# Expert grids built in pairs at every second row, in one PSUM bank spread by one operation

**Profiler page.** The page is one execution under the profiler, slowest core; times in us unless marked ns, Lnnn a source line. Parts: engine busy times, 40 slices in busy tenths (PEclk is TensorE's granted clock), DMA queues, the critical chain, the costliest instruction groups (busy, mean ns, idle before and its releaser), DMA issues.

```text
span 1740.9 us, 32150 instructions
## 1 busy us (share of the span) xinstructions
PE 1651.7 (95%) x12786; PEld 1506.7 (87%) x12786; DVE 895.1 (51%) x1888; ACT 917.8 (53%) x1541; POOL 1193.6 (69%) x500
## 2 busy tenths in 40 slices
PE   6988999999999999999999999888999998989997
PEld 6976999999999998777788888667999986789997
DVE  6978446991266665788611115866220067652101
ACT  5576655444543435555566665565553446655532
POOL 4552777888777777777788887115888861168885
PEclk9999999999999999999999999999999999999999
DMA  6432555655555555555566664513656654145663
GB/s 209 159 103 68 184 166 172 182 183 181 174 166 167 163 169 165 164 169 166 182 193 193 193 194 144 178 46 116 179 184 183 187 153 157 50 133 183 185 190 110
DMA packets 79604, 280.43 MB, mean 161 GB/s; under 512 B 8672, under 2 KB 9440, under 8 KB 79200
## 3 DMA queue, kind: packets, MB, share of 16 engines
q1 hardware_dynamic: 79456, 278.38, 51.8%
HBM read 277.30 MB, written 1.05 MB: 160 GB/s over the span
## 4 chain that ended last, share of the span: by engine, by line
PE 63%; issue 4%; DVE 3%; POOL 2%; ACT 1%; POOLq 0%; DVEq 0%; ACTq 0%
PE ps L2627 14%; PE ps L2008 12%; PE ps L2306 10%; PE ps L2634 7%; PE ps L2605 4%; PE ps L2606 3%; PE ps L2610 3%; POOL wl L199 2%; PE ps L2064 1%; PE ps L2591 1%; PE ps L371 1%; PE ps L2593 1%; PE ps L2130 1%; DVE small L390 1%; PE ps L2069 1%
## 5 line engine op out<-in xcount | busy, mean ns | idle before, releaser
L199 POOL TENSOR_TENSOR wl<-slots,wh 128x1024 fp32r<-128x1024 f32 x236 | 569.7, 2417 | 377.9 <-ACT wh L184 370.8
L2413 POOL TENSOR_TENSOR wl<-slots,wh 128x1024 fp32r<-128x1024 f32 x256 | 619.1, 2420 | 153.5 <-ACT wh L2353 151.4
L2353 ACT ACTIVATE wh<-slots 128x1024 fp32r<-128x1024 f32 x256 | 271.3, 1060 | 378.9 <-issue 244.9
L184 ACT ACTIVATE wh<-slots 128x1024 fp32r<-128x1024 f32 x236 | 249.4, 1060 | 263.5 <-PE ps L2306 105.5
L2605 PE MATMUL ps<-xh,wh 128*128 128x256 f32 x1024 | 255.6, 287 | 0.9 <-ACT small L2392 0.9
L2606 PE MATMUL ps<-xl,wh 128*128 128x256 f32 x1024 | 250.4, 282 | 0.0
L2605 PEld LDWEIGHTS ps<-xh,wh 128*128 128x128 f32 x1024 | 195.5, 191 | 1.2 <-ACT small L2392 1.1
L2606 PEld LDWEIGHTS ps<-xl,wh 128*128 128x128 f32 x1024 | 195.9, 191 | 0.0
L2627 PE MATMUL ps<-wh,xh 128*128 128x512 f32 x508 | 162.1, 400 | 2.8 <-DVE xl L2539 2.8
L2627 PE MATMUL ps<-wh,xl 128*128 128x512 f32 x508 | 157.7, 392 | 0.0
L2610 PE MATMUL ps<-xh,wl 128*128 128x256 f32 x1024 | 143.6, 283 | 0.6 <-POOL wl L2413 0.6
(11 more groups left out here) (383 smaller groups left out, 3140.5 us busy)
## 6 DMA issues: line engine op xcount, KB each, us to landing
slots<-w SPq DMA_DIRECT2D x260, 512.0 KB, 3.6
slots<-wu SPq DMA_DIRECT2D x128, 512.0 KB, 3.5
slots<-wv SPq DMA_DIRECT2D x128, 512.0 KB, 3.5
arena<-bias SPq DMA_DIRECT2D x1, 2048.0 KB, 8.1
h<-xT SPq DMA_DIRECT2D x2, 512.0 KB, 5.4
arena<-keys SPq DMA_DIRECT2D x1, 1024.0 KB, 5.7
yT<-y_out SPq DMA_DIRECT2D x2, 512.0 KB, 2.7
layer<-consts SPq DMA_DIRECT2D x1, 800.0 KB, 5.3
```

What stands on the lines that cost most here:

```text
L184: act.activation(self.hi[:, n % 2, :], self.slots[:, u % SLOTS, :], ACT.Copy).then_inc(self.rounded, 1)
L199: pool.tensor_tensor(self.lo[:, n % 2, :], self.slots[:, self.order[n] % SLOTS, :], self.hi[:, n % 2, :].bitcast(F32), ALU.subtract).then_ ...
L2353: act.activation(whv[:, r % 2, :], slots_v[:, r % SLOTS, :], ACT.Copy).then_inc(w_hi, 1)
L2413: pool.tensor_tensor(wlv[:, r % 2, :], slots_v[:, r % SLOTS, :], whv[:, r % 2, :].bitcast(F32), ALU.subtract).then_inc(w_lo, 1)
```

**Old kernel.**

- median of 3 runs: 1742.39 us
- profiled execution, its own time: 1742.68 us
- its span in the profile: 1740.9 us
- busy: TensorE, weight loads, VectorE, ScalarE, GpSimd: 95%, 87%, 51%, 53%, 69%
- idle of TensorE from 680 to 840 us (down rows with grids): 2.1 us of 160
- up row without a grid, from row to row at 457 to 463 us: 2.88 us
- up row with a grid, at 654 to 657 us: 3.19 us
- idle of TensorE before a down row until VectorE's rest of A (line 2627): 2.8 us in 4 waits
- VectorE operations on 256 and on 512 elements (lines 2508, 2512): 422 ns, 680 ns

**Task.**

```python
def peer_mixer(xn, w_query, sub_keys, u_tab, v_tab):
    # s = q . sub_keys; two top-16 lists, their sums, top 16 again
    ...
    expert = (i1 * N_SUB_KEYS + i2)            # 8 heads x 16 experts a token, of 16384
    gate = softmax(best)
    a = einsum('cd,ced->ce', xb, u_tab[eb])
    w = gb * gelu(a)
    return einsum('ce,ced->cd', w, v_tab[eb])
```

**Modification.** Two grids (eight tokens) form a pair. TensorE builds both at once, at every second row, into one bank of 512 columns, and VectorE multiplies them into A by one operation. The first pair comes after up row 61, the last up pair after row 127, the others after the odd down rows 1 to 59. The preparations on the way to the grids (an exponential, the transposes of the choices and their copies) move to earlier up rows. In the down rows VectorE's order becomes: marks, rest_a, marks, rest_a, spread.

```diff
@@ ScalarE
-                        act.wait_ge(g_done, GROUPS * (row // HALF + 1))
+                        act.wait_ge(g_done, PAIRS * (row // HALF + 1))
...
-                for r in range(2, HALF - 8):
+                for r in range(2, HALF - 20):
                     up_row(r)
                 act.wait_ge(s_x5, 1)
                 act.activation(gate, gate, ACT.Exp).then_inc(s_e5, 1)
-                for r in range(HALF - 8, HALF):
+                for r in range(HALF - 20, HALF - 12):
                     up_row(r)
...
-                for r in range(HALF, NE2 - 2):
+                for r in range(HALF - 12, NE2 - 1):
                     up_row(r)
-                up_row(NE2 - 2)
                 round_a(0)
@@ VectorE
-        GRIDS = 2
+        PAIRS, GRID_ROW = GROUPS // 2, HALF - 3
...
+                def spread(p):
+                    dve.wait_ge(g_full, 2 * p + 2)
+                    half, first = p // PAIRS, 8 * (p % PAIRS)
+                    a = A[:, HALF * half:HALF * (half + 1), first:first + 8]
+                    grid = psum[4 + p % 2].rearrange("p (t e) -> p e t", t=8)
                     dve.scalar_tensor_tensor(a, grid, 1.0 / GATE_SCALE, a, ALU.mult, ALU.mult).then_inc(g_done, 1)
...
-                for half in range(2):
-                    if half:
-                        rest_a(0)
-                    marks(half, 0)
-                    gated_marks(half, 0)
-                    dve.wait_ge(a_drained, HALF // 2 * (half + 1))
-                    if half:
-                        dve.wait_ge(lo_done, NE2)
-                        rest_a(1)
-                    row = 2
-                    for n in range(1, GROUPS):
-                        marks(half, n)
-                        gated_marks(half, n)
-                        spread(half, n - 1)
-                        if half and grids_ahead(row) == n + 1:
-                            rest_a(row)
-                            row += 1
-                    spread(half, GROUPS - 1)
-                for row in range(row, NE2):
+                for p in range(2 * PAIRS):
+                    half, first = p // PAIRS, 2 * (p % PAIRS)
+                    marks(half, first)
+                    gated_marks(half, first)
+                    if p == PAIRS + 2:
+                        dve.wait_ge(lo_done, NE2)
+                        rest_a(1)
+                    elif p > PAIRS + 2:
+                        rest_a(2 * p - 2 * PAIRS - 2)
+                    marks(half, first + 1)
+                    gated_marks(half, first + 1)
+                    if p == PAIRS + 2:
+                        rest_a(2)
+                    elif p > PAIRS + 2:
+                        rest_a(2 * p - 2 * PAIRS - 1)
+                    if p >= 2:
+                        if p in (2, PAIRS + 2):
+                            dve.wait_ge(a_drained, HALF // 2 * (p // PAIRS + 1))
+                        spread(p - 2)
+                    if p == PAIRS + 1:
+                        rest_a(0)
+                    elif p == PAIRS + 2:
+                        rest_a(3)
+                for row in range(2 * PAIRS - 2, NE2):
+                    if row < 2 * PAIRS:
+                        spread(row)
                     rest_a(row)
@@ TensorE
-                def grid(half, n):
...
+                def grids(p):
+                    if p >= 2:
+                        pe.wait_ge(g_done, p - 1)
+                    bank = psum[4 + p % 2]
+                    for n in range(2):
+                        pe.wait_ge(g_one, 2 * p + n + 1)
+                        for t in range(4):
+                            out = bank[:, (4 * n + t) * HALF:(4 * n + t + 1) * HALF]
...
-                for r in range(2, HALF):
+                for r in range(2, HALF - 14):
                     up_row(r)
...
-                pe.wait_ge(s_slot, 3)
-                for row in range(HALF):
-                    up_row(HALF + row)
-                    for n in range(grids_ahead(row), grids_ahead(row + 1)):
-                        grid(0, n)
+                for r in range(HALF - 14, NE2):
+                    up_row(r)
+                    if r == GRID_ROW - 1:
+                        pe.wait_ge(s_slot, 3)
+                    if r >= GRID_ROW and (r - GRID_ROW) % 2 == 0:
+                        grids((r - GRID_ROW) // 2)
                 for row in range(HALF):
                     down_row(row)
-                    for n in range(grids_ahead(row), grids_ahead(row + 1)):
-                        grid(1, n)
+                    p = (NE2 + row - GRID_ROW) // 2
+                    if row % 2 and p < 2 * PAIRS:
+                        grids(p)
```

More of the change, by code:

```diff
@@ L1327, in build @@
         s_v = view(U + 4096, TT, PH * 2, NSUB)
-        def grids_ahead(row):
-            return min(GROUPS, row * 16 // 15)
         eq = ps[:, 2048:3072].rearrange("p (j n) -> p j n", n=TOPK)
@@ L2076, in rotate @@
                 banks.close(pe.matmul(bank[:, 0:n * T], lconst(matrix), source, start=True, stop=True), job)
-            pe.wait_ge(g_done, 2 * GROUPS)
+            pe.wait_ge(g_done, 2 * PAIRS)
             for l in range(LAYERS):
@@ L2580, in key_scores @@
                                 banks.close(ins, ("ps", 4 * t + 2 * m + k))
-                def grid(half, n):
[L2584 to L2595, removed]
+                def grids(p):
[6 more added lines that the diff above has]
+                            out = bank[:, (4 * n + t) * HALF:(4 * n + t + 1) * HALF]
+                            pe.matmul(out, oh1[:, n, t, :], oh2[:, n, 0, t, :], start=(n + t == 0), stop=False,
+                                      skip_group_check=True)
+                            ins = pe.matmul(out, oh1[:, n, t, :], oh2[:, n, 1, t, :], start=False,
+                                            stop=(n == 1 and t == 3), skip_group_check=True)
+                        ins.then_inc(g_full, 1)
                 def up_row(r):
```

**Forecast.** TensorE was taken to bound the table stage. Pairs 8.3 us apart instead of 6.35 lose 57 us over 29 pairs, the rest of the change gives about 4 back: 1795 us, range 1784 to 1805.

**Effect.** The kernel now needs 4.8% more time.

The changed kernel takes 1826.71 us (median of 4 runs, 1825.01 to 1827.49) against 1742.41 us of the kernel before in the same comparison: ratio 1.0479, 95% interval 1.0462 to 1.0495. It is slower, as forecast, but by 84 us instead of 53, and outside the range of 1784 to 1805 us. The mean granted TensorE clock of the whole execution was 0.969 to 0.971 in all four runs, so the profiled one is no exception; in the kernel before, in the runs beside the experiments, it was 0.987 to 0.990.

What follows compares the result with a forecast made beforehand.

Steps and rivals of the forecast that it cites:

- chain: Down rows: A's rounding for row q+2, its subtraction, the spread, then TensorE's next pair; 8.3 us from pair to pair.
- The bound: Table stage: TensorE limits it, idling under 2%, apart from one 0.71 us wait per cycle of fifteen down rows.
- The wait: Down rows: the late spread puts pairs 8.3 us apart instead of 6.35, losing 57 us over 29 pairs.
- The savings: Up and down rows: paired grids, four short waits and idle at stage borders give 9 to 12 us.
- the 8.3 us from pair to pair: Down rows: the sum 3.37 + 3.77 + 0.33 + 0.68 + 0.15 us, applied over 29 pairs.
- the first term of the sum: Down rows on TensorE: 3.37 us for the pair, the row before and its restart.
- The other side: Down rows: if the spread is not behind row q+2's rounding, only savings remain: about 1731 us; faster was given 0.04.

**Why the prediction was right in its chain and wrong in its size.**

**Main cause.** TensorE builds a pair of gate grids in one PSUM bank behind every odd down row q, and VectorE's multiplication of an earlier pair into A (the spread) frees that bank. Before each of the last 29 pairs the change makes VectorE take the low part of A for the next two rows (q+1 and q+2) ahead of this spread. In its program order ScalarE rounds A for row q+2 only after it has rounded weights into the buffer that row q's products just left, so the spread ends after row q has ended, and TensorE idles 1.96 us per pair, 56.9 us in all. The idle lets TensorE's granted clock fall to 1.2 GHz for 3.4 us in 20 of the 29 intervals from pair to pair, which costs another 31.9 us. With the two subtractions moved behind the spread and nothing else changed, the kernel took 1731.2 us instead of 1826.7.

**The bound: right.** The prediction said that TensorE limits the stage. With the order mended it was busy through the whole 175.54 us from the pair behind down row 1 to the one behind row 59.

**The wait: right, to 0.14 us.** It was to be 8.3 us from pair to pair: 3.37 us for the pair, the row behind it and its restart, 3.77 from the next row's start to the subtraction for row q+2, 0.33 to the spread, 0.68 for the spread and 0.15 to TensorE. Measured at full clock: 8.16 us, by 3.31, 3.77, 0.34, 0.68 and 0.06. The same 58 rows before the change took 183.0 us (184 forecast), so the loss at full clock was 53.6 us, where 57 was said.

**The savings: right over the kernel, too large for the part that the wait leaves.** Over the kernel 9 to 12 us were to be saved, which gives about 1731 us without the wait; the kernel with both subtractions behind the spread took 1731.2. That the figures meet so closely is partly luck: the kernel before took 1743.8 us beside it, so 12.5 us were saved, a little over the range. In its trace 7.4 us of that are in the 58 down rows (175.5 instead of 183.0). In the changed kernel itself the part of the savings outside the waits was 2 us (2.6 up to the pair behind down row 1, less 0.6 behind the last), where 4 was said.

**The failing step: the 8.3 us from pair to pair, with "3.37 is the pair, the row before and its restart" in it, taken as fixed for all 29 pairs.** The sum used row times from a trace in which TensorE never stood still for long, for a kernel in which it stood still 1.96 us in every 8.16 (by the forecast about 2 us). What the prediction left out, and so put at nothing, is what idle does to the clock. The mean granted clock from 676 to 945 us was 0.87; 20 intervals took 9.76 us instead of 8.16, and the first term of the sum was 4.88 us instead of 3.31 in a long interval (767.45 to 772.33 us). This omission cost 31.9 us and was in neither the sum nor the range; the forecast of 1795 missed the 1826.7 measured by 31.7, as the wait that was 3 us too large and the savings that were 2 us too large nearly cancel. With extra products of no effect put in the place of the idle, and VectorE's order kept, the clock stayed full and the kernel took 1799.2 us, 3.8 of which are the filling's own excess: close to the 1795 forecast.

The Trainium skill, page "TensorE: Matmul & The Clock Gate", section "What's actually happening", states that the gate has only two settings, half and full rate. This trace agrees: inside a long interval the granted clock reads 0.50 or 1.00, products of 512 columns start about 0.43 us or 0.23 us apart, and 0.83 is the mean of an interval with both. The same page of the Trainium skill, in its section "HAM oscillation — how this bites in real kernels" (HAM is its name for the part that sets the gate), tells of a matmul kernel that loses its clock again and again to waits of about 3 to 5 us for transfers between its bursts. The 20 long intervals here show the same loss, behind waits of only 1.96 us, and for a PSUM bank.

**The other side.** The prediction also said that only the savings are left if the spread does not stand behind ScalarE's rounding of A for row q+2. That was incomplete. With only that subtraction moved, a wait of 0.83 us remained, because the one for row q+1 also waits for ScalarE, and the second marks (1.6 us) and the spread come behind it: 1761.0 us, still 1% slower than before. With VectorE's operations the only ones moved, both had to move.

**What to carry to other kernels.**

When an engine works in program order, put the operation that frees the bottleneck engine's buffer ahead of every operation that must wait for a third engine; here the two subtractions and the spread of each of 29 pairs, in another order, are worth 95 us. Follow each wait of the new order back to the latest event that it needs, and ask whether that event lies behind the point where the bottleneck engine will ask. If the answer puts idle into TensorE, ask whether the clock must be added to the price: rows measured in a busy stretch can be too short for a kernel that waits between them (here by 1.6 us in 20 of 29 intervals, with 1.96 us of idle in each, and not at all with 0.83 us).

**What the runs showed of the hardware.**

- With 1.96 us of idle before every pair of grids (TensorE busy 6.19 of 8.16 us at full clock) the granted clock fell to 1.2 GHz in 20 of 29 intervals, so one lost microsecond of waiting brought over half a microsecond of slower work (56.9 and 31.9 us). With 0.83 us of idle in every 7.03 us it stayed at 1.00. In each of the 20 the granted clock fell 0.3 to 1.5 us after TensorE had started the pair, not during the idle itself, and was full again 3.4 us later.
- Products with a zero stationary operand, which change nothing in the sum, kept the clock at its full level: with 17 of 256 columns (1.87 us) in the place of each wait, the granted clock was 1.00 over 240 us, where it had been 0.87.
- An operation of VectorE over 512 elements from PSUM took 0.68 us, against 2 x 0.42 us for two over 256; but as such operations start about 0.08 us before the one ahead has ended, two small ones in a row cost about 0.67 us (0.33 to 0.34 from one start to the next) and the large one 0.60 (683.63 to 684.23 us).
